# Attention with values and probabilities split in two: three rounded products, the rests of the probabilities by GpSimd

**Profile.** The page is one execution under the profiler, slowest core; times in us unless marked ns, Lnnn a source line. Parts: engine busy times, 40 slices in busy tenths (PEclk is TensorE's granted clock), DMA queues, the critical chain, the costliest instruction groups (busy, mean ns, idle before and its releaser), DMA issues. The chain is left out here.

```text
span 4488.6 us, 80710 instructions
## 1 busy us (share of the span) xinstructions
PE 3876.8 (86%) x33188; PEld 3120.3 (70%) x33188; DVE 2077.2 (46%) x2848; ACT 1337.2 (30%) x1837; POOL 1068.1 (24%) x844
## 2 busy tenths in 40 slices
PE   6999559678887999999997999469679788999997
PEld 3888435456766888888885887345557677888886
DVE  3465755565557332232235243755555564332334
ACT  5121333233333312211225221333243334222223
POOL 1000510004521322332332000510015413243333
PEclk9999679799998999999998999679889899999998
DMA  5444130000012111101120334130010021111112
GB/s 191 162 159 160 54 116 1 18 30 12 5 56 89 47 35 36 37 33 42 37 80 19 127 121 146 48 113 1 18 39 5 32 85 66 47 46 48 47 47 94
DMA packets 72136, 285.77 MB, mean 64 GB/s; under 512 B 8000, under 2 KB 11328, under 8 KB 66880
## 3 DMA queue, kind: packets, MB, share of 16 engines
q1 hardware_dynamic: 55744, 201.53, 13.0%
q10 hardware_dynamic: 16128, 80.49, 4.9%
HBM read 226.67 MB, written 47.45 MB: 61 GB/s over the span
## 5 line engine op out<-in xcount | busy, mean ns | idle before, releaser
L3241 DVE SCALAR_TENSOR_TENSOR y<-ps,taps,y 128x1023 f32<-128x1023 f32 (+1 forms) x132 | 134.2, 1016 | 864.8 <-DVEq L3239 858.3
L496 PE MATMUL ps<-h_hi,wu_hi 128*128 128x512 f32 x1680 | 460.0, 371 | 9.6 <-PEq L3141 9.6
L496 PE MATMUL ps<-h_hi,wu_raw_rest 128*128 128x512 f32 x1680 | 459.3, 371 | 0.0
L496 PE MATMUL ps<-h_whole_rest,wu_hi 128*128 128x512 f32 x1680 | 459.0, 371 | 0.0
L3333 POOL TENSOR_TENSOR wu_raw_rest<-wu_raw,wu_hi 128x1024 fp32r<-128x1024 f32 x84 | 201.3, 2397 | 1030.9 <-POOLq L3332 1030.9
L496 PE MATMUL ps<-h_hi,w_hi 128*128 128x512 f32 (+1 forms) x1200 | 313.8, 366 | 34.5 <-PEq L492 34.5
L496 PEld LDWEIGHTS ps<-h_hi,wu_hi 128*128 128x128 f32 x1680 | 294.4, 188 | 66.0 <-issue 9.9
L496 PEld LDWEIGHTS ps<-h_hi,wu_raw_rest 128*128 128x128 f32 x1680 | 294.6, 188 | 56.4
L496 PEld LDWEIGHTS ps<-h_whole_rest,wu_hi 128*128 128x128 f32 x1680 | 294.1, 188 | 56.3
L496 PE MATMUL ps<-h_hi,w_raw_rest 128*128 128x512 f32 (+1 forms) x1200 | 312.4, 364 | 0.0
L496 PE MATMUL ps<-h_whole_rest,w_hi 128*128 128x512 f32 (+1 forms) x1200 | 312.1, 364 | 0.0
(11 more groups left out here) (402 smaller groups left out, 7718.9 us busy)
## 6 DMA issues: line engine op xcount, KB each, us to landing
wu_raw<-in_w_up_dram SPq DMA_DIRECT2D x88, 512.0 KB, 3.3
w_raw<-in_w_in_dram SPq DMA_DIRECT2D x54, 512.0 KB, 4.6
ada_w<-in_ada_rest_dram ACTq DMA_DIRECT2D x27, 1024.0 KB, 6.1
rows<-rows ACTq DMA_DIRECT2D x42, 640.0 KB, 4.7
wd_raw<-in_w_down_dram SPq DMA_DIRECT2D x40, 512.0 KB, 4.2
ada_w<-in_ada_rest_dram ACTq DMA_DIRECT2D x27, 512.0 KB, 4.8
h_whole<-rows SPq DMA_DIRECT2D x20, 640.0 KB, 7.3
wd_raw<-in_w_out_dram SPq DMA_DIRECT2D x16, 512.0 KB, 3.3
```

Of the source, the lines that this page charges most:

```text
L496: mm = pe.matmul(ps[:, lo:lo + width], w[a][:, t, :], rhs[b][:, t, lo:lo + width], start=(t == 0 and i == 0), stop=(t == n_k - 1 and i == 2))
L3241: dve.scalar_tensor_tensor(y[:, s, lo + 1:hi], ps[s][:, lo:hi - 1], k.taps[:, s, 0:1], y[:, s, lo + 1:hi], ALU.mult, ALU.add).then_inc(own ...
```

**Starting point.**

| | us |
|---|---|
| median of 3 runs | 4490.98 (4489.02 to 4492.21) |
| the profiled execution, time | 4490.53 |
| the profiled execution, span | 4488.6 |
| PE busy | 3876.8 (86%) |
| DVE busy | 2077.2 (46%) |
| ACT busy | 1337.2 (30%) |
| POOL busy | 1068.1 (24%) |
| mean granted clock of TensorE | 0.931 |

**Reference program.**

```python
def softmax_attend(q, k, v):
    s = jnp.einsum('bkgqd,bksd->bkgqs', q, k).astype(F32) * HEAD_DIM ** -0.5
    p = jax.nn.softmax(s, axis=-1).astype(v.dtype)
    return jnp.einsum('bkgqs,bksd->bkgqd', p, v)

def global_gqa(q_c, kv_c, q_l, kv_l, q_gain, k_gain, cos, sin, with_ctx):
    ...
    keys = jnp.concatenate([k_c, k_l], axis=2)
    vals = jnp.concatenate([v_c, v_l], axis=2)
    ...
    o_l = lax.map(lambda q_blk: softmax_attend(q_blk, keys, vals), qb)
    ...

def window_gqa(q_c, kv_c, q_l, kv_l, sink, cos, sin, with_ctx):
    ...
    valid = (jnp.abs(q_pos - k_pos) <= WINDOW) & (k_pos >= 0) & (k_pos < length)
    s_band = jnp.where(valid, s_band, NEG)
    s_ctx = jnp.einsum('bkgnqd,bksd->bkgnqs', qb, k_c).astype(F32) * scale
    ...
    p = jax.nn.softmax(jnp.concatenate([s_band, s_ctx, sink_col], axis=-1), axis=-1).astype(v_l.dtype)
    o_l = (jnp.einsum('bkgnqs,bknsd->bkgnqd', p[..., :n_band], v_band)
           + jnp.einsum('bkgnqs,bksd->bkgnqd', p[..., n_band:n_band + n_ctx], v_c))
    ...
```

**Change tried.** The values VO are split into VO_hi, rounded by ScalarE, and VO_lo, their rest, by GpSimd, once a phase. The exponential is taken twice by ScalarE: once rounded (`prob_hi`) and once whole (`prob`); GpSimd subtracts the two into `prob_lo`. TensorE computes VO_hi prob_hi and VO_lo prob_hi for the unit, and VO_hi prob_lo one unit later, behind the `products` of the unit after next. The score banks come free with the second exponential. `output` moves from unit 0 to unit 1 of the next block. For space, `prob_hi` and `masks` lie where constants (`mix`) were, which are loaded again in `gdn_rows_phase`; VO_lo lies on VO, so the ones in VO are written again by GpSimd in the second rows phase; the sinks lie in `extra`.

```diff
@@ -33,6 +33,7 @@
 FG = 2
+MIX_AT = 221152
 N_FG = KF // FG
@@ -637,7 +638,8 @@
                 load(sp, 0, N_IN - 2)
-                sp.dma_start(k.mix[:, 0:N_MIX - N_BASE], a["consts"][:, N_BASE:N_MIX]).then_inc(mix_in, 16)
+                k.mix_source = a["consts"][:, N_BASE:N_MIX]
+                sp.dma_start(k.mix[:, 0:N_MIX - N_BASE], k.mix_source).then_inc(mix_in, 16)
 
@@ -806,6 +808,7 @@
                                 "decay_done").split())
+        mix_back = k.mark("mix_back")
         sq_done, pool_sq, sums_done, ln_done, root_done, unit_done = (
@@ -820,7 +823,9 @@
                     sp.dma_start(qkv[:, j, :], k.rows[T_GDN[j]]).then_inc(values_in.sem, 16)
+                sp.dma_start(k.mix[:, 0:N_MIX - N_BASE], k.mix_source).then_inc(mix_back.sem, 16)
                 sp.wait_ge(values_in.sem, values_in.at(32))
+                sp.wait_ge(mix_back.sem, mix_back.at(16))
 
@@ -890,6 +895,7 @@
             m.base += 16
+        mix_back.base += 16
         values_in.base += 32
@@ -2417,9 +2423,11 @@
                 else:
+                    pool.memset(VO[:, :, :, HD:P], 1.0).then_inc(zero_done.sem, 1)
                     for g in range(2):
+                        pool.wait_ge(zero_done.sem, zero_done.at(g + 1))
                         zero_queries(g).then_inc(zero_done.sem, 1)
-                        pool.wait_ge(zero_done.sem, zero_done.at(g + 1))
+                    pool.wait_ge(zero_done.sem, zero_done.at(3))
 
@@ -2446,7 +2454,7 @@
         for m, n in ((sin_done, 3), (cos_done, 3), (added, 3), (vt_done, 1), (vo_done, 2), (hi_done, 6), (lo_dve, 6),
-                     (dup_in, 96), (zero_done, 9 if normed else 2)):
+                     (dup_in, 96), (zero_done, 9 if normed else 3)):
             m.base += n
@@ -2498,7 +2506,7 @@
 
-def attention_phase(k, QA, QB, KA, KB, VO, oT_tile, window, with_ctx, ahead=None):
+def attention_phase(k, QA, QB, KA, KB, VO, extra, oT_tile, window, with_ctx, ahead=None):
 
@@ -2510,19 +2518,23 @@
     with k.phase() as st:
-        masks = k.sb(st, "masks", [P, 3, P], F32R)
-        prob = k.sb(st, "prob", [P, 3, 512])
+        masks = k.nc.alloc_sbuf_tensor_at(f"masks_{k.count}", [P, 3, P], F32R, offset=MIX_AT + 4 * 3 * 512)
+        VO, VO_lo = VO
+        VO_hi = k.sb(st, "VO_hi", [P, 2, NT, P], F32R)
+        prob_hi = k.nc.alloc_sbuf_tensor_at(f"prob_hi_{k.count}", [P, 3, 512], F32R, offset=MIX_AT)
+        prob, prob_lo = k.twin(st, "prob", [P, 3, 512])
         negm = k.sb(st, "negm", [P, 3, 4])
         share = k.sb(st, "share", [HD, 2, 512])
-        sinks = k.sb(st, "sinks", [P, 3, 512])
+        if window:
+            sinks = extra[:, 0:2, :].rearrange("p a n -> p (a n)")[:, 0:3 * 512].rearrange("p (a n) -> p a n", n=512)
         scores = k.banks(st, "scores", 3)
...
         names = ("masks_in s1_done max_done neg_done mrow_done mhi_done mlo_done sink_done s2_done prob_done "
-                 "pv_done den_done share_done out_done").split()
+                 "pv_done den_done share_done out_done vo_hi_done vo_lo_done whole_done rest_done").split()
         masks_in, s1_done, max_done, neg_done, mrow_done, mhi_done, mlo_done, sink_done, s2_done, prob_done, \
-            pv_done, den_done, share_done, out_done = (k.mark(n) for n in names)
+            pv_done, den_done, share_done, out_done, vo_hi_done, vo_lo_done, whole_done, rest_done = (k.mark(n) for n in names)
         blocks = query_blocks(window, with_ctx)
@@ -2592,7 +2604,7 @@
                     if u >= 2:
-                        pe.wait_ge(prob_done.sem, prob_done.at(u - 1))
+                        pe.wait_ge(whole_done.sem, whole_done.at(u - 1))
                     for key, h, q, w, at, out, bands in blocks[n].units[i]:
@@ -2608,11 +2620,19 @@
                         pe.wait_ge(out_done.sem, out_done.at(n - 1))
+                    pe.wait_ge(vo_lo_done.sem, vo_lo_done.at(g + 1))
                     pe.wait_ge(prob_done.sem, prob_done.at(u + 1))
                     for e, (key, h, q, w, at, out, bands) in enumerate(blocks[n].units[i]):
-                        mm = pe.matmul(outs[n % 2][:, out:out + w], VO[:, g, key, :], prob[:, u % 3, at:at + w],
-                                       start=(i == 0 and e == 0), stop=(i == len(blocks[n].units) - 1),
-                                       skip_group_check=True)
+                        for v in (VO_hi, VO_lo):
+                            pe.matmul(outs[n % 2][:, out:out + w], v[:, g, key, :], prob_hi[:, u % 3, at:at + w],
+                                      start=(i == 0 and e == 0 and v is VO_hi), stop=False, skip_group_check=True)
+
+                def values_of_rest(n, i):
+                    g, u = blocks[n].g, first_unit[n] + i
+                    pe.wait_ge(rest_done.sem, rest_done.at(u + 1))
+                    for key, h, q, w, at, out, bands in blocks[n].units[i]:
+                        mm = pe.matmul(outs[n % 2][:, out:out + w], VO_hi[:, g, key, :], prob_lo[:, u % 3, at:at + w],
+                                       start=False, stop=(i == len(blocks[n].units) - 1), skip_group_check=True)
                     mm.then_inc(pv_done.sem, 1)
@@ -2630,11 +2650,16 @@
                             products(n + 1, 0)
+                        if i:
+                            values_of_rest(n, i - 1)
+                        elif n:
+                            values_of_rest(n - 1, len(blocks[n - 1].units) - 1)
                         values(n, i)
...
                             max_rows(n + 1)
+                values_of_rest(count - 1, len(blocks[count - 1].units) - 1)
 
@@ -2644,8 +2669,10 @@
                         act.wait_ge(pv_done.sem, pv_done.at(u - 2))
+                    act.activation(prob_hi[:, u % 3, 0:w], turned[u % 2][:, 0:w], ACT.Exp, scale=scale)\
+                        .then_inc(prob_done.sem, 1)
                     act.activation(prob[:, u % 3, 0:w], turned[u % 2][:, 0:w], ACT.Exp, scale=scale)\
-                        .then_inc(prob_done.sem, 1)
+                        .then_inc(whole_done.sem, 1)
 
@@ -2667,6 +2694,8 @@
                     .then_inc(masks_in.sem, 1)
+                for g in range(2):
+                    act.activation(VO_hi[:, g, :, :], VO[:, g, :, :], ACT.Copy).then_inc(vo_hi_done.sem, 1)
                 rows(0)
@@ -2678,6 +2707,20 @@
                             rows(n + 1)
+
+            @block.gpsimd
+            def _(pool):
+                for g in range(2):
+                    pool.wait_ge(vo_hi_done.sem, vo_hi_done.at(g + 1))
+                    pool.tensor_tensor(VO_lo[:, g, :, :], VO[:, g, :, :], VO_hi[:, g, :, :].bitcast(F32), ALU.subtract)\
+                        .then_inc(vo_lo_done.sem, 1)
+                for n in range(count):
+                    for i in range(len(blocks[n].units)):
+                        u = first_unit[n] + i
+                        w = sum(piece[3] for piece in blocks[n].units[i])
+                        pool.wait_ge(whole_done.sem, whole_done.at(u + 1))
+                        pool.tensor_tensor(prob_lo[:, u % 3, 0:w], prob[:, u % 3, 0:w], prob_hi[:, u % 3, 0:w].bitcast(F32),
+                                           ALU.subtract).then_inc(rest_done.sem, 1)
 
@@ -2740,7 +2783,7 @@
                             rows(n + 1)
-                        if n and i == 0:
+                        if n and i == min(1, len(blocks[n].units) - 1):
                             output(n - 1)
@@ -2748,8 +2791,10 @@
             m.base += 4 * count
-        for m in (s2_done, prob_done, pv_done):
+        for m in (s2_done, prob_done, pv_done, whole_done, rest_done):
             m.base += first_unit[count]
+        for m in (vo_hi_done, vo_lo_done):
+            m.base += 2
         if window:
@@ -2769,7 +2814,7 @@
         KA, KB = (k.sb(st, n, [P, 2, T], F32R) for n in ("KA", "KB"))
-        VO = k.sb(st, "VO", [P, 2, NT, P])
+        VO, VO_lo = k.twin(st, "VO", [P, 2, NT, P])
         assert k.nc.sbuf_base == k.table_at
@@ -2777,9 +2822,9 @@
         attention_rows_phase(k, full, True, extra, QA, QB, KA, KB, VO)
-        attention_phase(k, QA, QB, KA, KB, VO, 2, False, with_ctx, window)
+        attention_phase(k, QA, QB, KA, KB, (VO, VO_lo), None, 2, False, with_ctx, window)
         attention_rows_phase(k, window, False, extra, QA, QB, KA, KB, VO)
-        attention_phase(k, QA, QB, KA, KB, VO, 4, True, with_ctx)
+        attention_phase(k, QA, QB, KA, KB, (VO, VO_lo), extra, 4, True, with_ctx)
         k.table_ahead.base += 16
```

**Outcome.** The kernel now needs 1.2% more time.

| | before | after |
|---|---|---|
| median, us | 4490.0 (4484.48 to 4492.21, 4 runs) | 4541.91 (4533.50 to 4550.33, 4 runs) |
| ratio, 95% interval | | 1.0118 [1.0100, 1.0136] |
| the profiled execution, time / span, us | 4490.53 / 4488.6 | 4533.50 / 4531.7 |
| PE busy, us | 3876.8 | 3869.5 |
| DVE busy, us | 2077.2 | 2077.6 |

What follows compares the result with a forecast made beforehand. The prediction took TensorE to bound the kernel in the global phase. Cheaper products saved 41 us, less 11 (VectorE's chain), 6 (window), 6 (rests) and 6 (phase ends): 12 us, giving 4,479 us, range 4,460 to 4,496 us.

Steps and rivals of the forecast that it cites:

- the term for the window phases: Window phases: cheaper products in 16 blocks of 2,432 columns save 13 us, half of it, 6 us, counted as lost.
- the price of the products: TensorE, global phase: three rounded 512-column products of values take 0.69 us instead of 0.86, 0.17 us less.
- most of the gain is given back in the global phase: Global phase: cheaper products save 27 us over 16 blocks of 10 units, but not all can be kept.
- VectorE's chain: Global blocks: TensorE's wait for the maximum after an output stays, so units 0 to 3 lose 0.7 us, 11 us over 16 blocks.
- the wait for the rests: Global units 7 to 9: product to rest takes about 3.1 us, TensorE has 2.3 us of other work; 0.4 us a block, 6 us.
- the ends of the four phases: The last unit of each of the four attention phases ends 1.4 us later: 6 us charged.
- The strongest way to the other side: Global units: GpSimd's 1.9 us subtraction outlasts TensorE's 1.7 us; 0.2 us more a unit, about 4,520 us; slower had chance 0.16.

**Why the prediction was wrong.**

I forecast 4,479 us, 12 us faster; measured were 4,542 us, 52 us slower. The main cause is one line of the change: VectorE's output (4.8 us) moved from behind the maximum of unit 0 to behind the maximum and the rows subtraction of unit 1. With that line alone in the kernel before the time was 4550.0 us, and with that line alone undone in the changed kernel 4481.2 us.

**The step that failed** is the term for the window phases. The forecast gave them 13 us for the cheaper products and counted half of it, 6 us, as lost, by busy shares alone (VectorE 33.69 of 50 us, TensorE 45.43). It put the moved output at nothing, without a word on it. With 3 us more lost at the ends of these phases, 4 us of gain were left. Measured were 54 us of loss in the two window phases, and 3.2 us of gain once the output was put back. So half of 13 us was no bad size for the cheaper products; what failed is the order on VectorE.

In the global phase the move does nothing, since in nearly all blocks unit 1 has neither a maximum nor a rows subtraction: VectorE's order stays maximum, output, maximum. In the window phase each of units 0 to 3 has a maximum, and the rows come in unit 1. There the move puts the wait for ScalarE's sink (1.59 us) and a subtraction (0.7 us) ahead of the output, and the output ahead of the maximum of unit 2. TensorE has given its scores of unit 2 long before that maximum comes, and stands 3.93 us before those of unit 3, which need the banks that the maximum frees. VectorE doesn't take the ready reduction first; "TensorE: Matmul & The Clock Gate" in the Trainium skill (Architectural detail) calls its queue strict FIFO, and the trace agrees, with scores ready by 930.6 and reduced at 935.01. A window block grew from 12.9 to 17.1 us.

**A cost that no term held** is TensorE's clock. Behind the 3.93 us it was granted 0.50 and the next products took 4.97 us; the same products took 2.84 us at a clock of 1.00, in the kernel with the output put ahead of the rows subtraction. So 2.1 us of the 4.2 us that a window block lost are the clock. In that kernel TensorE waited 2.45 us in such a block, and the whole took 4503.6 us.

**Right: the price of the products.** A full-precision product of 512 columns was put at 0.86 us and three rounded ones at 0.69. A unit without a maximum fell from 1.32 to 1.18 us, 0.14 us less where 0.17 were forecast.

**Right: most of the gain is given back in the global phase.** Of 27 us the forecast kept about 7, after 11 us lost to VectorE's chain, 6 us to the wait for the rests and 3 us at the two ends. The two global phases became 7.6 us shorter in the changed kernel and 5.9 us with the output put back. VectorE's chain from scores to maximum, put at 0.7 us a block, was the right reason: TensorE's wait for the maximum behind an output grew from 0.75 to 1.39 us in the block at 746 us, and its wait before the rows of maxima from 0.31 to 0.47 us, 0.8 us together.

**Wrong in kind, not in sum: the wait for the rests.** The forecast charged 6 us, 0.4 us a global block, for waits on GpSimd's subtraction. TensorE hardly waits for it; in the block looked at the largest gap before such a product is 0.06 us (737.13 to 737.19), and over the whole kernel its matmuls stood idle for it four times, 1.5 us in all, each time in layer 1. At the end of a block it waits for the QB rows that VectorE subtracts, 0.23 us (735.17 to 735.40), 0.06 us before (737.21 to 737.27), which the forecast did not have. This was read from the trace and not tried apart. The 6 us charged for the ends of the four phases no run shows by themselves.

**The strongest way to the other side was wrong.** It had GpSimd's subtraction at 1.9 us, outlasting TensorE's unit. It takes 1.28 us for 512 columns, a little over the 1.2 us of the estimate. With the order restored and all of GpSimd's work in place the kernel took 4481.2 us against 4492.1 us before, 11 us faster: the split itself did what the forecast gave it (12 us). That the sums agree so well is in part luck, since the wait for the rests was charged and isn't there, while each unit saved 0.03 us less than forecast and the chain and the QB rows cost a little more.

**What to carry to other kernels.**

Read a diff for lines that only change the order on an engine, and for each one walk through that engine's list in every stage that shares the code: the same condition on a unit number was empty in the global phase and cost 58 us in the window phase. Ask what a long instruction group is put behind (a wait for another engine?) and what is then put behind it (something that frees a buffer of the engine that sets the pace). A busy share of 33.69 in 50 us says nothing on that: it fell to 24.86 while a block of the stage became a third longer. A wait on TensorE should be priced with the clock that follows it.

**What the runs showed of the hardware.**

- TensorE's granted clock, 0.50 being the lower of its two levels: all twelve waits of 3.90 to 4.21 us in the window phases of the changed kernel were followed by products at half clock, and so were all twelve of 3.71 to 4.05 us with the move alone. Of twelve waits of 2.24 to 2.48 us (output ahead of the rows) four were, of twelve of 1.17 to 1.55 us (output put back) two, and of eleven of 0.97 to 1.25 us (before) none. What sets apart the six among the shorter waits, the runs don't show. Between two blocks of which one fell to 0.50, a wait longer by 1.5 us cost 3.6 us.
- GpSimd's subtraction of 512 columns took 1.28 us in the attention phases, and that of 1,280 columns 2.90 us, beside 2.40 us for 1,024 in the feed-forward stage.
- ScalarE's exponential takes the same time with a rounded output (598 ns) as with a whole one (593 ns), and the second one of a pair starts 0.49 us behind the first.
